# The first expert pair of each layer: its rows formed on TensorE by token-slot matrices instead of gathered

**Trace summary.** The page is one execution under the profiler, slowest core; times in us unless marked ns, Lnnn a source line. Parts: engine busy times, 40 slices in busy tenths (PEclk is TensorE's granted clock), DMA queues, the critical chain, the costliest instruction groups (busy, mean ns, idle before and its releaser), DMA issues.

```text
span 876.8 us, 10314 instructions
## 1 busy us (share of the span) xinstructions
PE 786.5 (90%) x3985; PEld 374.6 (43%) x3985; DVE 248.8 (28%) x559; ACT 244.6 (28%) x587; POOL 99.2 (11%) x165
## 2 busy tenths in 40 slices
PE   7999999999999989997887888899899998796975
PEld 6544544455455643332332333397333332232321
DVE  1022328566462351111011111454411111110106
ACT  5321436554344411211111111364012211111101
POOL 2000000000002510111001101040111111101000
PEclk9999999999999999999898999999999998899998
DMA  7997130300002959999999999998599999999985
GB/s 258 236 310 296 44 96 1 97 1 1 1 1 72 421 222 336 416 421 420 421 420 419 419 409 401 362 419 354 236 394 419 419 419 421 422 417 415 407 312 221
DMA packets 75968, 258.09 MB, mean 294 GB/s; under 512 B 28049, under 2 KB 29585, under 8 KB 55952
## 3 DMA queue, kind: packets, MB, share of 16 engines
q1 hardware_dynamic: 66992, 241.16, 70.3%
q0 software_dynamic: 8928, 16.27, 5.0%
HBM read 247.44 MB, written 26.21 MB: 312 GB/s over the span
## 4 chain that ended last, share of the span: by engine, by line
PE 77%; DMA 7%; DVE 6%; issue 5%; ACT 3%; SPq 2%; DVEq 0%; POOLq 0%
PE ps L1919 24%; PE ps L1644 11%; PE ps L1933 10%; PE ps L1796 6%; PE ps L1913 3%; DMA w_pair<-in_w_exp_up_dram 3%; PE ps L1709 3%; PE ps L1609 3%; DMA rest<-in_w_exp_down_dram 2%; PE ps L1852 2%; PE ps L1721 2%; PE ps L1864 2%; PE ps L2052 2%; PE ps L1626 2%; SPq L449 1%
## 5 line engine op out<-in xcount | busy, mean ns | idle before, releaser
L1919 PE MATMUL ps<-w_pair,tmp 128*64 128x512 f32 x704 | 173.2, 648 | 41.4 <-issue 26.5
L1919 PEld LDWEIGHTS ps<-w_pair,tmp 128*64 128x64 f32 x704 | 56.1, 149 | 144.6 <-issue 129.6
L1644 PE MATMUL ps<-w_pair,norm 128*128 128x512 f32 (+1 forms) x256 | 98.7, 545 | 0.4 <-ACT norm L827 0.4
L1112 DVE TENSOR_TENSOR tmp<-tmp,ps 128x256 f32<-128x256 f32 x32 | 13.5, 421 | 293.4 <-ACT tmp L997 293.4
L997 ACT ACTIVATE tmp<-ps 128x256 f32<-128x256 f32 x32 | 12.3, 383 | 270.8 <-PE ps L1919 270.8
L1933 PE MATMUL ps<-w_pair,tmp 128*64 128x512 f32 x336 | 76.7, 598 | 2.1 <-ACT tmp L1000 2.0
L1919 PE MATMUL ps<-norm,tmp 128*64 128x512 f32 x320 | 72.6, 607 | 4.8 <-issue 3.0
L1644 PEld LDWEIGHTS ps<-w_pair,norm 128*128 128x128 f32 x256 | 48.2, 190 | 47.4 <-issue 44.6
L684 POOL DMA_INDIRECT expert_rows<-tmp x30 | 30.0, 1001 | 327.5 <-DVE tmp L1511 327.5
L1796 PE MATMUL ps<-w_pair,norm 128*128 128x512 f32 x128 | 58.0, 593 | 0.0
L992 ACT ACTIVATE tmp<-ps,gains 128x128 f32<-128x128 f32 x128 | 36.5, 368 | 58.8 <-PE ps L1913 58.8
(11 more groups left out here) (243 smaller groups left out, 832.6 us busy)
## 6 DMA issues: line engine op xcount, KB each, us to landing
w_pair<-in_w_exp_gate_dram SPq DMA_DIRECT2D x44, 1024.0 KB, 17.8
w_pair<-in_w_exp_up_dram SPq DMA_DIRECT2D x44, 1024.0 KB, 23.4
w_pair<-in_w_exp_down_dram SPq DMA_DIRECT2D x38, 1024.0 KB, 24.6
rest<-in_w_exp_down_dram SPq DMA_DIRECT2D x22, 1024.0 KB, 23.2
norm<-in_w_exp_gate_dram SPq DMA_DIRECT2D x20, 1024.0 KB
norm<-in_w_exp_up_dram SPq DMA_DIRECT2D x20, 1024.0 KB
w_pair<-in_w_in_dram SPq DMA_DIRECT2D x4, 2048.0 KB, 14.4
norm<-expert_rows SPq DMA_DIRECT2D x16, 512.0 KB, 8.3
```

The source lines that it names most:

```text
L1644: ins = mm(bank(4 + i % 4)[:, 0:n], xT[:, k, b * P:(b + 1) * P], w[:, k, :], start=(k == 0), stop=(k == KD - 1))
L1919: ins = mm(bank(2)[64 * a:64 * a + 64, :], xgT[:, k, 64 * a:64 * a + 64], gu[w][:, a, :, k * FE:(k + 1) * FE], start=(k == 0), stop=(k == ...
```

**Starting point.**

| | us |
|---|---|
| median of 3 runs | 877.62 |
| lowest to highest | 876.82 to 878.22 |
| time of the profiled execution | 878.53 |
| its span in the profile | 876.8 |
| TensorE busy | 786.5 |
| VectorE busy | 248.8 |
| ScalarE busy | 244.6 |
| GpSimd busy | 99.2 |

**Task.**

```python
def rms_norm(x, gain):
    y = xf * lax.rsqrt(jnp.mean(xf * xf, axis=-1, keepdims=True) + EPS)
    return (y * gain).astype(x.dtype)

def hierarchical_moe(xn, ...):          # 4 groups of 8 experts, D_EXPERT = 256
    lg = xn @ w_rg + b_rg; pg = softmax(lg); g_sel = argmax(lg)
    le_sel = (xn @ w_re + b_re) of the chosen group
    top_v, top_i = lax.top_k(le_sel, 2)
    combine = softmax(top_v) * max(pg)   # at the two chosen experts, else 0
    for g in range(4):
        h = silu(xn @ w_gate[g]) * (xn @ w_up[g])
        y = y + (h * combine[g]) @ w_down[g]
    return y

for layer in range(2):
    x = x + mixer(rms_norm(x, ...))
    x = x + hierarchical_moe(rms_norm(x, ffn_norm[layer]), ...)
```

**Modification.** Each layer gets, per block of 128 tokens, a 128 x 128 matrix "first" that holds the token's 1/rms where a slot of pair 0 is one of the token's two slots, and 0 elsewhere. It comes from the slot numbers s and s' by a test on a quadratic: (s + s')c - c*c = s*s' exactly where the column number c is s or s'. TensorE multiplies it with the rows of x that lie in SBUF, four blocks per half of the channels; ScalarE and VectorE copy the two halves out, and TensorE transposes them. Pair 0 is no longer gathered. The unused matmuls before its transposes are gone, and those earlier in the routing go from 20 to 18 and from 14 to 6. In layer 0 the second half of pair 2's gate and up weights no longer waits for pair 0's transposes.

```diff
# VectorE, route(l): after the slot numbers "sl"
+                tt(rt["sum2"], rt["sl"][:, 0:NB], rt["sl"][:, NB:2 * NB], ALU.add)
+                link(tt(rt["prod2"], rt["sl"][:, 0:NB], rt["sl"][:, NB:2 * NB], ALU.mult))
+                def quadratic(b):
+                    return ve.scalar_tensor_tensor(quad[:, b * P:(b + 1) * P], col128[:, :], rt["sum2"][:, b:b + 1],
+                                                   rt["col2"], ALU.mult, ALU.subtract)
+                link(quadratic(0))
+                for b in range(NB):
+                    if b + 1 < NB:
+                        ins = quadratic(b + 1)
+                    ve.tensor_scalar(rt["first"][:, b * P:(b + 1) * P], quad[:, b * P:(b + 1) * P],
+                                     rt["prod2"][:, b:b + 1], rstd[:, n * NB + b:n * NB + b + 1],
+                                     ALU.is_equal, ALU.mult).then_inc(s_oh, 1)
+                    if b + 1 < NB:
+                        link(ins)
                 link(ve.tensor_copy(rt["sli"], rt["sl"]))
...
                 tt(OA, bc(col128[:, :], 1, [P, 8, P]), bc(rt["pm"], 2, [P, 8, P]), ALU.is_equal).then_inc(s_r7, 1)
+                dve.wait_ge(s_fh, 3 * l + 2)
+                ve.tensor_copy(xg[0][:, 512:1024], bank(1)).then_inc(s_fr, 1)
                 dve.wait_ge(s_r8, l + 1)
...
                 ve.tensor_scalar(scatter_at[:, :], bank(4)[:, 0:PAIRS], EMPTY, None, ALU.add)
+                dve.wait_ge(s_xp, pair(l, 0))
+                slots_out(n).then_inc(s_xe, 1)
# ScalarE, experts(l)
-                act.wait_ge(s_xp, pair(l, 0))
+                act.wait_ge(s_fh, 3 * l + 1)
+                a.activation(xg[0][:, 0:512], bank(0), ACT.Copy).then_inc(s_fr, 1)
+                act.wait_ge(s_fh, 3 * l + 3)
                 slots_out().then_inc(s_xe, 1)
# TensorE, route(l) and experts(l)
-                keep_warm(20, bank(7))
+                keep_warm(18, bank(7))
...
-                keep_warm(14, bank(4))
+                keep_warm(6, bank(4))
+                for h in range(2):
+                    for b in range(NB):
+                        pe_.wait_ge(s_oh, NB * l + b + 1)
+                        ins = mm(bank(h), rt["first"][:, b * P:(b + 1) * P], x3[:, b, 512 * h:512 * h + 512],
+                                 start=(b == 0), stop=(b == NB - 1))
+                    ins.then_inc(s_fh, 1)
                 pe_.wait_ge(s_r7, l + 1)
...
                 ins.then_inc(s_r8, 1)
+                pe_.wait_ge(s_fr, 2 * (l + 1))
+                xv = xg[0].rearrange("p (c k) -> p k c", k=KD)
+                for k in range(KD):
+                    ins = te.transpose(bank(k // 4)[:, (k % 4) * P:(k % 4 + 1) * P], xv[:, k, :], ident[:, :])
+                    if k == 3:
+                        ins.then_inc(s_fh, 1)
+                ins.then_inc(s_xp, 1)
...
-                keep_warm(46 if l == 0 else 34, bank(0))
-                transpose_pair(0)
# GpSimd, experts(l)
-                for i in range(2):
-                    gather_rows(xg[i], gather_at[:, i:i + 1]).then_inc(s_xg[i], 16)
+                gather_rows(xg[1], gather_at[:, 1:2]).then_inc(s_xg[1], 16)
# SyncE
                 load_gate_up(l, 2, 0)
                 if l == 0:
-                    sp.wait_ge(s_xp, 1)
+                    load_router(sp, 1)
                 load_gate_up(l, 2, 1)
-                if l == 0:
-                    load_router(sp, 1)
```

More of the change, by code:

```diff
@@ L269, in build @@
         s_r6 = sem("route_prefix")
+        s_oh = sem("first_pair_onehot")
+        s_fh = sem("first_pair_steps")
+        s_fr = sem("first_pair_rows_ready")
         s_r7 = sem("route_slots")
@@ L294, in build @@
         s_lm = sem("last_rows_mixed")
-        s_z0 = sem("zeros_ready")
         s_zst = sem("zeros_stored")
@@ L370, in buffer_fill @@
         def buffer_fill(l, i):
+            if i % 2 == 0:
+                return (MAIN // 2 - 1) * l + i // 2
             return MAIN // 2 * l + i // 2 + 1
@@ L395, in build @@
         take("t8", 32); take("mi", 4); take("h1", 32); take("les2", 32); take("m2", 4); take("h2", 32)
-        take("O", 256); take("Ob", 128, BF16); take("sE", 4); take("p1", 4); take("sl", 8); take("sli", 8, I32)
-        take("pm", 8, I32); take("pc", 8, I32); take("cnt", 1); take("ovc", 8)
-        take("ovs", 1); take("ovB", 128, BF16); take("B", 32); take("ge", 128); take("A", 128); take("pS", 256)
+        take("O", 256); take("Ob", 128, BF16); take("sE", 4); take("p1", 4); take("cnt", 1); take("ovc", 8)
+        take("ovs", 1); take("ovB", 128, BF16)
+        at[0] = max(at[0], KD * P)
+        take("sl", 8); take("sli", 8, I32); take("sum2", 4); take("prod2", 4)
+        take("pm", 8, I32); take("pc", 8, I32); take("B", 32); ge_at = at[0]; take("ge", 128); take("A", 128); take("pS", 256)
         take("tabc", 512); take("tabr", 16); take("nst", 8); take("nsr", 1); take("tge", PAIRS)
         take("OCh", 8 * PAIRS); take("OC", 16 * PAIRS, BF16); take("OA", 1024, BF16); take("is_last", 8)
+        at[0] = max(at[0], 2816)
+        take("col2", P); take("first", NB * P)
+        quad = TMP[:, 2048 + ge_at:2048 + ge_at + NB * P]
         assert at[0] <= 3840, at[0]
@@ L501, in _ @@
             load_down(0, 0)
-            sp.wait_ge(s_z0, 1)
+            sp.wait_ge(s_const, 1)
             sp.dma_start(out_dram.rearrange("(r p) d -> p r d", p=P), zeros.unsqueeze(1).to_broadcast([P, 8, D]))\
@@ L631, in _ @@
             link(g.memset(zeros, 0.0))
-            pool.sem_inc(s_z0, 1)
+            pool.sem_inc(s_const, 1)
             g.memset(ident[:, :], 0.0)
@@ L831, in _ @@
             act.wait_ge(s_gain, 16)
-            act.wait_ge(s_const, 1)
+            act.wait_ge(s_const, 2)
             x_out(0)
@@ L1013, in experts @@
                     act.wait_ge(s_gud, half(l, i, 1))
+                    if i == 0:
+                        act.wait_ge(s_pm, l + 1)
                     if i:
@@ L1331, in scale_probs @@
                 ins.then_inc(s_sc, 1)
-            dve.wait_ge(s_const, 2)
+            dve.wait_ge(s_const, 3)
             maxes(0)
@@ L1383, in _, with slots_out @@
                     mixer_add(2, 1)
+            def slots_out(n):
+                return tt(xgT[:, 4:8, :], bank(1).rearrange("p (k t) -> p k t", k=4),
+                          bc(gain_v[:, n, 4:8], 2, [P, 4, P]), ALU.mult)
             def route(l):
@@ L1388, in route @@
                 for b in range(NB):
+                    if b == NB - 1:
+                        dve.wait_ge(s_pbs, 1)
+                        tt(rt["col2"], col128[:, :], col128[:, :], ALU.mult)
                     if b in (0, NB - 1):
@@ L1454, in route @@
                 link(ve.tensor_single_scalar(rt["pc"], rt["sli"], 7, ALU.logical_shift_right))
-                dve.wait_ge(s_pbs, 1)
                 OA = rt["OA"].rearrange("p (a n) -> p a n", a=8)
@@ L1496, in experts @@
                 n = 1 + 2 * l
-                def slots_out():
-                    return tt(xgT[:, 4:8, :], bank(1).rearrange("p (k t) -> p k t", k=4),
-                              bc(gain_v[:, n, 4:8], 2, [P, 4, P]), ALU.mult)
                 def hidden():
@@ L1511, in rows_out @@
                     ve.tensor_copy(ys[i % 2][:, 512:1024], bank(5)).then_inc(s_yr, 1)
-                dve.wait_ge(s_xp, pair(l, 0))
-                slots_out().then_inc(s_xe, 1)
                 for i in range(MAIN):
@@ L1530, in experts @@
                                 dve.wait_ge(v_pe[l], 4 * j + 1)
-                                slots_out().then_inc(v_dve[l], 1)
+                                slots_out(n).then_inc(v_dve[l], 1)
                                 dve.wait_ge(v_act[l], 4 * j - 2)
@@ L1628, in logits @@
                 ins.then_inc(s_lg, 1)
-            pe_.wait_ge(s_const, 1)
+            pe_.wait_ge(s_const, 2)
             def project(ch, b):
```

**Predicted.** TensorE waits for a gather between routing and experts, and weight transfers bind the experts later. Gains of 7.3 us in layer 0 and 4.7 in layer 1, together 12.0, gave 866.0 us, range 862.8 to 871.0.

**Outcome.** New time over old: 0.991, so faster.

| | before | after |
|---|---|---|
| median, us | 877.62 | 870.48 |
| lowest to highest, us | 876.82 to 878.22 | 867.10 to 872.01 |
| time of the profiled execution, us | 878.53 | 872.01 |
| its span, us | 876.8 | 870.1 |
| TensorE busy, us | 786.5 | 781.8 |

The ratio is 0.991, with a 95% interval from 0.9888 to 0.9932. The kernel became faster by about 7.1 us. The runs after spread over 5 us, and the one that was profiled is the slowest of them.

A forecast was written before the change was run, and what follows sets the result against it.

The forecast's parts named there:

- The mechanism that the forecast priced: Between routing and experts, forming pair 0's rows replaces the gather's wait: layer 0 gains 7.3 us, layer 1 4.7, together 12.0.
- The wait between VectorE's slot one-hots: From the one-hots' end to pair 0's first products, TensorE waits for a gather: 12.67 us in layer 0, 10.08 in layer 1.
- What replaces that stretch: The new stretch before pair 0's products: 2.4 us of later one-hots plus about 3.0 us after them, 5.4 us.
- The added VectorE work before those one-hots end: Four quadratics at 1.14 us, four tests no more, sum and product some tenths: about 2.4 us in all.
- the eight new matmuls: TensorE's products forming pair 0's rows take about 0.44 us each and hide behind VectorE's later one-hots.
- The copy, the transposes and their evacuation: After the one-hots, a copy of 512 columns under 1.14 us, then transposes with evacuation 2.27 us: about 3.0 us.
- Layer 0's earlier request for pair 2 uses the same slack: Layer 0's earlier pair 2 weight load uses DMA slack in the layer's first slice; no time was given.
- what pair 0 gains is kept to the end of the layer: In the transfer-bound experts, pair 3's weights are requested when pair 0's products end, so transfers move forward with them; 12.0 us together.
- The rival named for no gain, half clock in both layers: Without filler TensorE runs at half speed, about 5 us a layer, pair 1's gather lands late: 878 us; within 0.2% chance 0.03.

The follow-up runs named there:

- run 17: Not a run's label: the words say that TensorE had executed 17 unused matmuls, in 3.83 us, ahead of the clock's fall.

**Why the prediction was right in direction and range, and where it missed.**

The forecast was 866.0 us in a range of 862.8 to 871.0, on a sum by which pair 0's products start 12.0 us earlier over both layers. Measured were 870.48 us, a gain of 7.1 us. The main cause of the outcome: with the gather's wait gone, the eight f32 products that form pair 0's rows hold it instead. They take 7.1 us a layer at full clock, so the forming of the rows gains only 3.4 us, measured with the old order of loads put back (874.33 against 877.75 us). The earlier loads of layer 0 give 3.1 us more, measured by themselves in the kernel before (874.61 us).

That the time lies in the range is in part luck. The mechanism that the forecast priced gives 3.4 us of its 12.0, and with that alone the time is 874.33 us, above the range. The earlier loads, to which the forecast gave no time, brought it in.

- The wait between VectorE's slot one-hots (the 0/1 matrices that mark each token's slots) and pair 0's first products was read rightly, 12.67 us in layer 0 and 10.08 in layer 1, and pair 0 no longer waits for a gather. What replaces that stretch measured 10.5 and 8.6 us, not 5.4.
- The added VectorE work before those one-hots end was forecast at 2.4 us and measured 2.47 in both layers.
- The step that failed: the eight new matmuls "take about 0.44 us each" and "hide" behind the one-hots. They take 0.89 us each. The price came from a row that shows 32 matmuls in 7.09 us on half arrays, two at a time. But the program issues 16 products there, which run as 8 side-by-side pairs of 0.89 us, and the trace has two records for each f32 product. A full-width product of 512 columns in f32 is thus two records of 0.44 us. The page before showed this: the 64 such products of the output projection stand there as 128 matmuls that took 58.0 us, 0.91 for each product. VectorE then waited 5.36 us for them in layer 0 and 3.45 us in layer 1, together 8.8 us, which covers the 8.4 us by which the 12.0 us of the forecast exceeds the 3.6 us seen in the two timelines. Of the 8.8 us, 1.9 come from half clock in layer 0; at full clock the wait is 3.45 us in either layer, as layer 0 shows in the run with six more unused matmuls. With each product run twice the time rose by 14.4 us, where sixteen times 0.89 us is 14.2: they lie on the path whole.
- The Trainium skill, in "FP8 and Floating Point Precision" under "TensorE Precision Notes", states that a true FP32 product takes four passes through the array. The trace agrees: 17 recorded bf16 matmuls of 512 columns took 3.83 us, 0.225 each, and an f32 product of as many columns took 0.89, four times that.
- The copy, the transposes and their evacuation were forecast at 3.0 us after VectorE's one-hots, and measured 2.73 us after the end of the products.
- "Layer 0's earlier request for pair 2 uses the same slack" was said without a time. With the router's weights of layer 1, which moved along, it is worth 3.1 us. The transfers bind layer 0 later (the DMA engines were busy in full from 336 to 548 us), and what they move while nothing else is requested needn't be moved there. The changed kernel moved 271 GB/s from 312 to 336 us, and with the old order put back 214.
- That what pair 0 gains is kept to the end of the layer held: with the old order put back pair 0 started 2.0 us earlier than before the change and layer 0 ended 1.9 us earlier.
- The rival named for no gain, half clock in both layers, came in part. In the profiled run the granted clock was 0.50 in layer 0 from 312 to 316 us, and the products took 9.04 us against 7.13 in layer 1, at full clock. With six more unused matmuls ahead of the products, the profile shows full clock in layer 0 and the fall in layer 1 instead, at 869.87 us, no clear difference; one profile doesn't show that the filler did either.

What stays open: how far the clock explains the spread of 5 us between runs of the changed kernel. Only one run of each kernel was profiled. Also open is what pair 2's weights and the router's weights are each worth, since they were moved together.

**What to carry to other kernels.**

Price a new matmul from a row of the same type by counting how many instructions of the program made its records. Where two instructions run side by side on half arrays, count the two as one: here 16 instructions in 7.09 us are 8 times 0.89 us, and neither 16 nor 32 is the number to divide by. When a wait is replaced by work, compare the end of that work with the end of what it is to hide behind: here it outlasted it by 3.4 us at full clock. Where transfers bind a later stage, a load moved into an idle stretch ahead of it is worth its transfer time, even if nothing that is near waits for it.

**What the runs showed of the hardware that was not expected.**

The fall of TensorE's clock moves about between places that do much the same. Before the change it was low in layer 0 at the start of the routing, where 20 unused matmuls took 6.17 us; the ranking's first matmul then started 0.40 us after the end of the VectorE work that it waits for, against 0.05 us in layer 1. After the change it fell a few microseconds later, where six took 2.51 us and the products behind them 9.04. With half of the products it was low in layer 0 at the start of the routing again (17 unused matmuls took 5.52 us) and fell a second time in layer 1, where the four products took 5.34 us against 3.70 in layer 0. Ahead of the fall in layer 0 after the change, and of this one in layer 1, TensorE had run 17 unused matmuls in 3.83 us and then only the small matmuls of the ranking, 0.9 us of work in 3.3 us. In layer 1 of the changed kernel it did just the same, and the clock stayed at full.
